# One core: block 1's share of the last output piece behind block 0's query, and the first sixteen expert choices in two rounds of eight

## What was changed

TensorE multiplies the last output piece by block first: all of block 0, then of block 1 only the products with the piece's low part; block 1's other products follow block 0's query, around the transposes and the key product of block 0. VectorE works out block 0's first eight indices by themselves, then adds block 1's slab (which it did ahead of the key choice), then works out the other eight, and takes block 1's transposed slab, the mean square and the inverse root after that. GpSimd starts the first four gathers upon the first eight indices. ScalarE rounds the fourth half of the query weights ahead of the root, and VectorE takes one dot product between the splits of the third and the fourth half. The last 512 columns of the gain move to the diagonal's buffer, and ScalarE writes the squares of the last slab to PSUM in place of a work buffer.

```diff
 squares = region(2 * D, 2 * D).rearrange("p (b n) -> p b n", b=NB)
+last_gain = diag[:].rearrange("p r n -> p (r n)")
...
                      ).then_inc(keys_loaded.sem, 16)
-sp.dma_start(ffn_gain.unsqueeze(1), layer_of(norm_ffn, l).partition_broadcast(P)).then_inc(gain_loaded.sem, 16)
+sp.dma_start(ffn_gain[:, 0:(NO - 1) * 512].unsqueeze(1), layer_of(norm_ffn, l)[:, 0:(NO - 1) * 512].partition_broadcast(P)
+             ).then_inc(gain_loaded.sem, 16)
+sp.dma_start(last_gain.unsqueeze(1), layer_of(norm_ffn, l)[:, (NO - 1) * 512:D].partition_broadcast(P)
+             ).then_inc(last_gain_loaded.sem, 16)
...
-for p in range(IN_PIECES, PIECES):
+for p in range(IN_PIECES, PIECES - 1):
     o = p // 4 - NS
...
 ht = [m[:].bitcast(F32R) for m in hT]
+def last_piece(b, js, parts, last=True):
+    p = PIECES - 1
+    w = [m[:].rearrange("p (c n) -> p c n", c=QC).bitcast(F32R) for m in (hi[p % HIS], lo[p % LOS])]
+    for i in js:
+        c = QC * 3 + i
+        for x, y in parts:
+            mm = pe.matmul(pair(NS + NO - 1)[:, b, :], ht[x][:, c, b * P:(b + 1) * P], w[y][:, i, :], start=False,
+                           stop=(last and c == NC - 1 and (x, y) == (1, 0)))
+    return mm
 q_out = PS[:, 6:8, :].rearrange("p b (m t) -> p (b m) t", m=2)
...
     pe.wait_ge(first_taken.sem, first_taken.upto(l, b + 1))
-    if b == 0:
-        pe.wait_ge(top_taken.sem, top_taken.upto(l, 0))
+    pe.wait_ge(top_taken.sem, top_taken.upto(l, b))
     for s in range(2):
...
 every, quarter = ((0, 0), (0, 1), (1, 0)), NC // 4
+pe.wait_ge(lo_ready.sem, lo_ready.upto(l, PIECES))
+last_piece(0, range(QC), every).then_inc(last_done.sem, 1)
+last_piece(1, range(QC), ((0, 1),)).then_inc(last_done.sem, 1)
+pe.wait_ge(wq_hi_ready.sem, wq_hi_ready.upto(l, 1))
+pe.wait_ge(turned_dve.sem, turned_dve.upto(l, 16 + NB * (NO - 1)))
+first_block(0, range(2 * quarter), ((0, 0), (1, 0)))
+turn_last(0)
 pe.wait_ge(wq_lo_ready.sem, wq_lo_ready.upto(l, 1))
-pe.wait_ge(turned_dve.sem, turned_dve.upto(l, 16 + NB * (NO - 1)))
-first_block(0, range(quarter), every)
-turn_last(0)
-first_block(0, range(quarter, 2 * quarter), every)
+first_block(0, range(2 * quarter), ((0, 1),))
 pe.wait_ge(wq_hi_ready.sem, wq_hi_ready.upto(l, 2))
...
 first_block(0, range(3 * quarter, NC), ((1, 0),)).then_inc(first_done.sem, 1)
+last_piece(1, [0, 1], ((0, 0), (1, 0)))
+turn_first(0)
+last_piece(1, [2], ((0, 0), (1, 0)))
+key_first(0)
+last_piece(1, [3], ((0, 0), (1, 0))).then_inc(pieces_used.sem, 1)
+first_block(1, range(NC // 2), every).then_inc(query_done.sem, 1)
+first_block(1, range(NC // 2, 3 * quarter), every)
 turn_last(1)
-turn_first(0)
-first_block(1, range(2), every)
-key_first(0)
-first_block(1, range(2, NC // 2), every).then_inc(query_done.sem, 1)
 pe.wait_ge(turned_dve.sem, turned_dve.upto(l, 16 + NB * NO))
-first_block(1, range(NC // 2, NC), every).then_inc(query_done.sem, 1)
+first_block(1, range(3 * quarter, NC), every).then_inc(query_done.sem, 1)
 turn_first(1)
...
+def square_last(b):
+    o = NO - 1
+    return act.activation(pair(NS + o)[:, 0, :], xs[:, b, o * 512:(o + 1) * 512], ACT.Square, accum_out=ssq[:, b, o:o + 1])
 def square(o):
...
 round_first(1)
-act.wait_ge(pieces_used.sem, pieces_used.upto(l, PIECES))
+act.wait_ge(last_done.sem, last_done.upto(l, 1))
 take_block(NO - 1, 0)
 act.wait_ge(last_taken.sem, last_taken.upto(l, 1))
-square_block(NO - 1, 0)
+square_last(0)
 act.wait_ge(first_done.sem, first_done.upto(l, 1))
 take_natural(0)
+take_first(0)
+round_first(2)
+act.wait_ge(last_taken.sem, last_taken.upto(l, 2))
 take_block(NO - 1, 1)
-take_first(0)
-act.wait_ge(last_taken.sem, last_taken.upto(l, 2))
-square_block(NO - 1, 1).then_inc(sumsq_ready.sem, 1)
-round_first(2)
+square_last(1).then_inc(sumsq_ready.sem, 1)
+act.wait_ge(query_done.sem, query_done.upto(l, 2))
+take_natural(1)
+round_first(3)
+take_first(1)
 act.wait_ge(var_ready.sem, var_ready.upto(l, 1))
 act.activation(rms[:], ss[:], ACT.Sqrt).then_inc(std_ready.sem, 1)
-act.wait_ge(query_done.sem, query_done.upto(l, 2))
-take_natural(1)
-take_first(1)
...
 gate_exp(0, 0)
-round_first(3)
 take_odd()
...
+pool.wait_ge(eight_ready.sem, eight_ready.upto(l, 1))
 for k in range(RING):
-    fetch_u(0, 0, k)
+    row("u", idx_u[0][:, k:k + 1], urow[k], u_free, k - RING + 1, u_loaded[k])
 stop_until(pool, "pool", wq_lo_ready.sem, wq_lo_ready.upto(l, QP))
 for k in range(RING, 2 * RING):
     row("u", idx_u[0][:, k:k + 1], vrow[k % RING], v_free, k - 2 * RING + 1, second_u_loaded[k % RING])
+pool.wait_ge(idx_ready.sem, idx_ready.upto(l, 1))
 for k in range(2 * RING, 3 * RING):
...
     dve.wait_ge(wq_hi_ready.sem, wq_hi_ready.upto(l, j + 1))
-    if r == 0:
-        dve.wait_ge(pieces_used.sem, pieces_used.upto(l, PIECES - 1 + s))
+    if j == 0:
+        dve.wait_ge(pieces_used.sem, pieces_used.upto(l, PIECES - 1))
+    elif j == 1:
+        dve.wait_ge(last_done.sem, last_done.upto(l, 2))
     lo_part, hi_part = (m[s][:].rearrange("p (c n) -> p c n", c=NC // 2) for m in (lo, hi))
...
     cols = slice((NO - 1) * 512, D)
+    dve.wait_ge(last_gain_loaded.sem, last_gain_loaded.upto(l, 16))
     dve.tensor_tensor(xs[:, b, cols], xs[:, b, cols], pair(NS + NO - 1)[:, b, :], ALU.add).then_inc(last_taken.sem, 1)
     dve.drain()
-    dve.tensor_tensor(hn[:, b, cols], xs[:, b, cols], ffn_gain[:, cols], ALU.mult).then_inc(last_ready.sem, 1)
+    dve.tensor_tensor(hn[:, b, cols], xs[:, b, cols], last_gain, ALU.mult).then_inc(last_ready.sem, 1)
...
 split_first(0)
-dve.wait_ge(pieces_used.sem, pieces_used.upto(l, PIECES))
+dve.wait_ge(last_done.sem, last_done.upto(l, 1))
 take_last(0)
 split_first(1)
 take_block(NO - 1, 0)
-take_last(1)
-take_block(NO - 1, 1)
...
-def choose_pairs(h, b, first=False):
-    if first and b == 0:
-        mean_square()
+def choose_pairs(h, b):
     top16(tops[:], sel, cand, cand2)
     dve.drain()
-    if first and b == 0:
-        invert(None, std_ready.upto(l, 1))
     dve.tensor_scalar(gsum[:, 0:1], tops[:, 0:1], rstd[:, b:b + 1], -1.0, ALU.mult, ALU.mult).then_inc(tops_ready.sem, 1)
...
     dve.drain().then_inc(idx_ready.sem, 1)
+    gates(h, b)
+def eight(n):
+    ks = slice(8 * n, 8 * n + 8)
+    k8 = [P, 8, TOPK]
+    dve.tensor_scalar(selhl[:, 0, ks], sel[:, ks], 4, None, ALU.logical_shift_right)
+    dve.tensor_scalar(selhl[:, 1, ks], sel[:, ks], 15, None, ALU.bitwise_and)
+    dve.drain()
+    dve.tensor_copy(selhlf[:, :, ks], selhl[:, :, ks])
+    dve.drain()
+    for s in range(2):
+        dve.tensor_tensor(hot[:, s, ks], bc(selhlf[:, s, ks].unsqueeze(2), k8),
+                          bc(const("iota").unsqueeze(1), k8), ALU.is_equal)
+    dve.drain()
+    for s in range(2):
+        dve.tensor_tensor(hot[:, s, ks], hot[:, s, ks], bc(topif[:, s, :].unsqueeze(1), k8), ALU.mult)
+    dve.drain()
+    dve.tensor_reduce(selidx[:, :, ks], hot[:, :, ks], AX_X, ALU.add)
+    dve.drain()
+    dve.scalar_tensor_tensor(out=idxf[:, ks], in0=selidx[:, 0, ks], scalar=float(NKEYS), in1=selidx[:, 1, ks],
+                             op0=ALU.mult, op1=ALU.add)
+    dve.drain()
+    dve.tensor_scalar(idx_u[0][:, ks], idxf[:, ks], layer_base[:, 0:1], None, ALU.add)
+    return dve.drain()
+def gates(h, b):
     dve.wait_ge(gate_exped.sem, l * GROUPS + h * NB + b + 1)
     dve.reciprocal(gsum[:, 1:2], gsum[:, 1:2])
     dve.drain()
     dve.tensor_scalar(gate[:, b, :], texp, gsum[:, 1:2], None, ALU.mult)
     dve.drain()
-def choose(h, b, first=False):
-    choose_first(h, b, first)
-    choose_second(h, b)
-    choose_pairs(h, b, first)
-    choose_halves(h, b)
-    choose_rows(h, b)
+def choose_early():
+    choose_first(0, 0, True)
+    choose_second(0, 0)
+    dve.max(tops[:, 0:8], cand)
+    dve.drain()
+    dve.max_index(sel[:, 0:8], tops[:, 0:8], cand)
+    dve.drain()
+    eight(0).then_inc(eight_ready.sem, 1)
+    dve.wait_ge(pieces_used.sem, pieces_used.upto(l, PIECES))
+    take_last(1)
+    dve.match_replace(cand2, tops[:, 0:8], cand, -3.0e38)
+    dve.drain()
+    dve.max(tops[:, 8:16], cand2)
+    dve.drain()
+    dve.max_index(sel[:, 8:16], tops[:, 8:16], cand2)
+    dve.drain()
+    eight(1).then_inc(idx_ready.sem, 1)
+    take_block(NO - 1, 1)
+    mean_square()
+    invert(None, std_ready.upto(l, 1))
+    dve.tensor_scalar(gsum[:, 0:1], tops[:, 0:1], rstd[:, 0:1], -1.0, ALU.mult, ALU.mult).then_inc(tops_ready.sem, 1)
...
     dots(h, b, [k + 2])
-    choose_pairs(hc, bc_, *first)
+    choose_pairs(hc, bc_)
     dots(h, b, [k + 3])
...
-choose(0, 0, first=True)
+choose_early()
 v_indices(0, 0)
 split_first(2)
+gates(0, 0)
+dots(0, 0, [0])
 split_first(3)
-dots_between(0, 0, 0, 0, 1, True)
-dots(0, 0, range(5, TOPK))
+dots_between(0, 0, 1, 0, 1, True)
+dots(0, 0, range(6, TOPK))
 activate(0, 0)
```

More of the change, by code:

```diff
@@ L357, in trunk @@
         out_taken = signal("out_taken", NO - 1)
+        last_done = signal("last_done", NB)
+        last_gain_loaded = signal("last_gain_loaded", 16)
         last_taken = signal("last_taken", NB)
@@ L372, in trunk @@
```

(1 more changed line is left out.)

## The program it belongs to

```python
def reference(x, norm_mix, w_in, w_out, ..., norm_ffn, peer_query, peer_sub_keys, peer_u, peer_v, norm_final):
    for l in range(DEPTH):                                  # DEPTH 2; x is (1, 256, 2048) float32
        h = rms_norm(x, norm_mix[l])
        x = x + hybrid_mixer(h, w_in[l], w_out[l], ...)      # attention, HGRN2, mLSTM, then y @ w_out
        h = rms_norm(x, norm_ffn[l])
        x = x + peer_ffn(h, peer_query[l], peer_sub_keys[l], peer_u[l], peer_v[l])
    return rms_norm(x, norm_final)

def peer_ffn(x, w_query, sub_keys, expert_u, expert_v):      # 8 heads, 128 keys a side, 16 experts each
    q = (xt @ w_query).reshape(t, PEER_HEADS, 2, PEER_KEY_DIM // 2)
    s1 = jnp.einsum('thd,hnd->thn', q[:, :, 0], sub_keys[0])
    s2 = jnp.einsum('thd,hnd->thn', q[:, :, 1], sub_keys[1])
    v1, i1 = lax.top_k(s1, PEER_TOPK)
    v2, i2 = lax.top_k(s2, PEER_TOPK)
    cand = (v1[..., :, None] + v2[..., None, :]).reshape(t, PEER_HEADS, PEER_TOPK * PEER_TOPK)
    cidx = (i1[..., :, None] * PEER_NKEYS + i2[..., None, :]).reshape(...)
    top_s, sel = lax.top_k(cand, PEER_TOPK)
    idx = jnp.take_along_axis(cidx, sel, axis=-1)
    gate = jax.nn.softmax(top_s, axis=-1)
    ...                                                      # per block of 128 tokens:
    pre = jnp.einsum('td,thkd->thk', xb, expert_u[ib])
    act = jax.nn.gelu(pre, approximate=False) * gb
    return jnp.einsum('thk,thkd->td', act, expert_v[ib])
```

## Where the time went without the edit

| what | value |
|---|---|
| median time | 3538.07 us |
| the profiled execution's own time | 3534.17 us |
| its span | 3532.0 us |
| PE busy | 2838.4 us (80%) |
| DVE busy | 2214.7 us (63%) |
| ACT busy | 759.6 us (22%) |
| POOL busy | 1231.5 us (35%) |
| gathers (queue q0), share of 16 DMA engines | 73.5%, 1073.81 MB |
| chain that ended last, by engine | DMA 48%, PE 38%, DVE 7%, issue 5% |

### One profiled run, no edit

One profiled execution on the slowest core, in us unless ns is written; L12 is line 12 of the kernel. 1 busy time (PEld: TensorE's weight loads), 2 busy tenths in 40 slices (PEclk: granted clock), 3 DMA queues, 4 the chain that ended last, 5 costly groups with the idle time before them and its releaser, 6 DMA issues.

```text
span 3532.0 us, 31004 instructions
## 1 busy us (share of the span) xinstructions
PE 2838.4 (80%) x10259; PEld 1624.4 (46%) x10259; DVE 2214.7 (63%) x3100; ACT 759.6 (22%) x1195; POOL 1231.5 (35%) x1028
## 2 busy tenths in 40 slices
PE   7999947877787788777789998478788778877776
PEld 7888733433342343232388787234234323432322
DVE  6776576566656666655567756766666666665655
ACT  4355411111111111111144553111111111111111
POOL 0000064444444445443300001544444444544442
PEclk9999979999999999999999999799999999999999
DMA  5446499999999999999944464999999999999998
GB/s 183 161 140 208 145 402 420 419 421 421 421 420 422 420 420 414 420 416 418 394 131 152 146 217 162 394 419 419 422 421 420 421 422 420 418 410 423 420 421 341
DMA packets 239645, 1243.69 MB, mean 352 GB/s; under 512 B 24680, under 2 KB 33072, under 8 KB 107440
## 3 DMA queue, kind: packets, MB, share of 16 engines
q0 software_dynamic: 147456, 1073.81, 73.5%
q1 hardware_dynamic: 92080, 168.51, 14.0%
HBM read 1240.14 MB, written 2.10 MB: 352 GB/s over the span
## 4 chain that ended last, share of the span: by engine, by line
DMA 48%; PE 38%; DVE 7%; issue 5%; POOL 1%; DVEq 1%; ACT 0%; SPq 0%; POOLq 0%; ACTq 0%
DMA work<-in_peer_v_dram,idx_v 45%; PE PS L510 18%; PE PS L851 16%; DMA work<-in_peer_u_dram,idx_u 2%; DVE work L1890 1%; DVE xs L1916 1%; POOL work L1251 1%; DVE lo L1384 1%; PE PS L566 1%; PE PS L608 0%; PE PS L631 0%; PE PS L620 0%; PE PS L786 0%; SPq L449 0%; ACT hi L928 0%
## 5 line engine op out<-in xcount | busy, mean ns | idle before, releaser
L851 PE MATMUL PS<-work,diag 128*128 128x512 f32 x3968 | 1856.7, 615 | 625.2 <-DMA work<-in_peer_v_dram,idx_v 460.6
L1890 DVE CUSTOM_DVE_ANT_0 work<-work,hn 128x2048 f32<-128x2048 f32 x512 | 1170.3, 2292 | 830.5 <-DMA work<-in_peer_u_dram,idx_u 824.8
L851 PEld LDWEIGHTS PS<-work,diag 128*128 128x128 f32 x3968 | 737.7, 194 | 1714.5 <-issue 1323.4
L1251 POOL DMA_INDIRECT work<-in_peer_u_dram,idx_u x512 | 661.5, 1292 | 1142.5 <-DVEq L1862 873.3
L1251 POOL DMA_INDIRECT work<-in_peer_v_dram,idx_v x512 | 569.8, 1113 | 1126.9 <-PE PS L851 998.3
L1182 ACT ACTIVATE diag<-cst,act_k 128x128 f32<-128x128 f32 x496 | 185.6, 397 | 1204.7 <-PE PS L851 1194.7
L510 PE MATMUL PS<-hT_hi,hi 128*128 128x256 f32 x960 | 287.0, 299 | 25.4 <-DVE lo L1734 14.0
L510 PE MATMUL PS<-hi,hT_hi 128*128 128x512 f32 (+1 forms) x704 | 276.0, 392 | 4.9 <-DVE lo L1384 4.9
L510 PE MATMUL PS<-hT_lo,hi 128*128 128x256 f32 x960 | 275.2, 287 | 0.0
L510 PE MATMUL PS<-hT_hi,lo 128*128 128x256 f32 x960 | 275.0, 286 | 0.0
L510 PE MATMUL PS<-lo,hT_hi 128*128 128x512 f32 (+1 forms) x704 | 269.7, 383 | 0.0
(11 more groups left out here) (266 smaller groups left out, 1669.1 us busy)
## 6 DMA issues: line engine op xcount, KB each, us to landing
raw<-in_w_in_dram SPq DMA_DIRECT2D x40, 1024.0 KB, 5.0
gain<-in_w_in_dram SPq DMA_DIRECT2D x38, 1024.0 KB, 5.0
raw<-in_peer_query_dram SPq DMA_DIRECT2D x24, 1024.0 KB, 15.9
raw<-in_w_out_dram SPq DMA_DIRECT2D x16, 1024.0 KB, 5.1
gain<-in_w_out_dram SPq DMA_DIRECT2D x16, 1024.0 KB, 5.1
work<-in_peer_query_dram SPq DMA_DIRECT2D x8, 1024.0 KB, 7.7
work<-in_peer_u_dram,idx_u POOLq DMA_INDIRECT x512, 16.4
work<-in_peer_v_dram,idx_v POOLq DMA_INDIRECT x512, 15.3
```

The source lines that it names most:

```text
L851: mm = pe.matmul(PS[:, j, :], diag[:, n % RING, :], vrow[n % RING][:, j * 512:(j + 1) * 512], start=(k == 0), stop=(k == (TOPK - 2 if last ...
L1251: pool.indirect_dma_start(out=dst, out_offset=None, in_=tables[table], in_offset=bass.IndirectOffsetOnAxis(ap=idx, axis=0)).then_inc(loade ...
L1890: dve.tensor_tensor_reduce(r, r, hn[:, b, :], 1.0, 0.0, ALU.mult, ALU.add, pre[:, b, k:k + 1]).then_inc(u_free.sem, 1)
```

## Forecast, written ahead of the run

The DMA engines bind from a layer's first expert gather on; first gathers start 4.5 us earlier, but a pause before the fifth loses 3.5 us per layer, about 7 in two: 3545 us, between 3533 and 3553.

## On the chip

The edit hardly moved the run time (+0.18%).

The changed kernel takes 3543.9 us (median of 20 runs, 3541.79 to 3552.09), beside 3537.62 us for the kernel before in the same measurement. The ratio is 1.0018, 95% interval 1.0012 to 1.0024: about 6.3 us slower. The recorded executions have spans of 3541.3 us and 3532.0 us; they lie further apart than the medians, because the recorded one of before (3534.17 us) lies 3.45 us under its median.

A forecast was written before the change was run, and what follows sets the result against it.

The forecast's parts named there:

- The earlier first gather: Layer's first gather: first issue at about 429.9 us instead of 434.0, the first four gathers starting some 4.5 us earlier.
- One term under it: Last output piece, 5.47 us of TensorE: half of it now goes behind block 0's query, off the way to the gather.
- The chain behind the indices: Block 1's slab added about 431.4, second round 435.7, take 436.4, then rounding to last split in line, ending near 450.
- The step from the pause to the time: DMA idles until about 452.5 us; fifth gather's data began near 449 before: 3.5 us lost per layer, about 7 in two.

## Looking back

### Why the forecast was right, and what it left out

The main cause of the slowdown is a pause of the DMA between the fourth and the fifth gathered row of each layer. Counted from the start of the first split of the raw query weights, the first data of layer 0 come at 21.5 us instead of 28.25, but the DMA then moves nothing from 32.25 to 42.5 us, where the kernel before has no pause. That is 10.25 us lost against 6.75 gained. Behind the pause the DMA is full in both kernels and moves the fifth to the twentieth row in 38.3 us, before in 38.0. So the sixteenth dot product of VectorE ends 4.1 us later. Layer 1 shows the same: data 7.0 us earlier, a pause of 10.75 us, the sixteenth product 3.3 us later. From there to the end of the kernel both traces take 1282.2 us, and between the layers 1672.0 and 1672.9. The two losses, 7.3 us in these two traces, carry the 6.3 us by which the medians differ.

Two runs moved the pause. With the fifth gather held back until VectorE had ended its second product, the products stayed where they were, the DMA resumed 1.0 and 1.25 us later in the two layers, and the sixteenth product ended 0.9 and 1.2 us later. This kernel took 3546.42 us. In the kernel before, a dot product put between the two last splits made a pause of about 1.5 us, and the sixteenth product ended 1.6 and 1.8 us later. The median rose by 1.9 us there, which is not clear of noise, and the later products moved too, but the DMA stayed full behind the pause.

Point by point:

- **The earlier first gather** was right in kind and size: 4.5 us were forecast, 3.9 us measured by the clock, 4.9 us when counted from the first split. One term under it was read wrongly: a third of the last output piece went behind block 0's query (8 of 24 products, 3.64 us stay of 5.47), not half. It was also right that none of the early start is kept. With the first gathers held back for all sixteen indices the kernel took 3544.48 us, the same.
- **The chain behind the indices** (slab, second round, take, query, rounding, root, splits) was right: the last split was put near 450 us and ends at 450.5. So was the pause: from 444.5 to 452.5 forecast, from 443.8 to 454.0 in the trace.
- **The step from the pause to the time**, 3.5 us lost per layer because the DMA engines bind the rest of the layer, held in this stretch: 4.1 and 3.3 us were measured. The DMA's share is 0.90 or more in every microsecond from 48 to 79 us after the first split, in both layers.
- **What was not in the sum** is the later dot products. The forecast listed VectorE's new work and its wait for the root only on the way to the last split. The same work stands ahead of all products, and they free the buffers of later gathers. The ninth product starts 65.5 us after the first split instead of 61.3. That makes a second limit, level with the first within some tenths of a microsecond. It shows as soon as the pause gets shorter. With the two last splits adjacent the DMA resumed some 2 us earlier and then ran short of gathers (357 and 364 GB/s where it had moved 419 and 423). The fifth to the twentieth row took 40.1 us instead of 38.3, and the kernel 3544.85 us, no less than before that edit. With the root of the mean square also taken ahead of ScalarE's wait for block 1's query, the products came 3.0 us earlier, and the kernel took 3538.12 us, level with before.
- **The number**, 3545 us forecast and 3543.9 measured, came out for the reason that was given. That the second limit did not go past the first was luck, since it had not been worked out.

Where VectorE's delay comes from can be read from the rows. From the start of the key choice to the ninth product VectorE takes 54.8 us instead of 48.7. 5.3 us of standing for the root are new; the 3.45 us of standing for the first gathered row are gone; block 1's slab (its addition, gain and take, about 2.2 us) moved into this stretch from ahead of it; two rounds of eight indices cost 2.7 us each, 5.4 together, where one round of sixteen took 3.5. That makes 5.3 - 3.45 + 2.2 + 1.9 = 6.0 us, against a key choice that starts 1.9 us earlier: 4.1 us net.

The Trainium skill, Perfetto Trace Analysis, section "Identifying the Most-Contended Engine", has the engine of highest occupancy (for the DMA, of highest HBM use) optimised first. In the changed kernel's stretch from 475 to 485 us that points to the DMA, at 419 and 423 GB/s, and in this trace the DMA does set the end. But a DMA that resumed some 2 us earlier brought nothing by itself, and products 3.0 us earlier beside it brought 6.7 us in two layers.

What stays open: why the kernel with the root first is level with before, though its sixteenth product ends 1.1 and 0.5 us later in the two layers; that is within the noise of these runs. Taking the root first without making the splits adjacent was not run, and neither were earlier products with the pause left as it is; by the full DMA the latter should gain nothing, which is argued and not shown.

### What to carry to other kernels

Where buffers come free by another engine's work, a gap in the transfers and a delay of that engine are two paths to the same row, and the later one counts. The chain of waits goes from a landed row back to its issue and names the engine that released it, also where the row then stood behind others. So look at the transfers in short windows as well: where they are full, a gap ahead of them counts in full; where they run short, the engine that frees the buffers binds. Two paths can be level, as here, and then a remedy for one of them gains nothing until the other is mended too. When work is moved off the way to the first transfer, look for everything that now stands behind it in the same engine's order, above all an instruction of another engine that comes late in that engine's own order, such as the root here: it became ready at 437.5 us and ran at 442.5, behind a rounding that it did not need.

### What the runs showed of the hardware that was not expected

TensorE's last 12 products of block 1's query took 2.94 us, 0.21 us from one to the next; the 36 products of a row of the chain before took 4.32 us, 0.12 each. The granted clock was 0.50 in that stretch (1.2 of 2.4 GHz), after TensorE had stood from 427 us on but for four transposes. So the slab's late place also made block 1's query, and with it the root, about 1.5 us slower than at the full clock, an estimate from these two spacings. By the ordering of the waits this lies inside the 5.29 us that VectorE stood for the root; it was not run by itself.

GpSimd's first gather lasted 2.98 us before and 1.07 us in the changed kernel. The first data came 3.5 us after its start before (24.75 to 28.25 us after the first split) and 1.7 us in the changed kernel (19.8 to 21.5), so a part of the earlier data is this. The reason was not looked into.
